# Modulation sums of a layer stack moved from TensorE to VectorE, with the attention of the layers re-staged by one step

### What is the reference?

```python
def hybrid_layer(x, mem, ...):          # twice
    z = h @ w_in
    o_a = dilated_mixer(...); o_b = moba_attn(...); o_m = memory_attn(...)
    y = gates[0] * (o_a @ w_pa) + gates[1] * (o_b @ w_pb) + gates[2] * (o_m @ w_pm)
    x = x + y @ w_o
    return x + square(relu(hm @ w_up)) @ w_down
...
def modulate(h, shift, scale):
    return h * (1 + scale[:, None, :]) + shift[:, None, :]
# shift and scale are slices of silu(c) @ w_mod + b_mod
```

### Which lines change?

Groups q = 1 and 2 of both layers (four of the six) are no longer multiplied by TensorE chunk by chunk. VectorE weighs each of a slot's four row chunks with its column of `silu(c)` and adds them (16 instructions a group, one row of the result), and TensorE then sums the partitions with four matmuls against ones. These two groups now follow units 57 and 62, not 56 and 60. The transposes of the context's second half go from behind unit 62 into the middle of unit 63. In the layers' attention, the outputs of a job come one step later, behind the transposes of the next job; scores, transposes and outputs stand together, and the gates' pieces come in one block a step, not two. In the second block's attention, the last matmul of a score takes all 128 rows, not 64, and the pieces of other work between the jobs start one job later.

```diff
-        14: (5, 0, 4), 15: (5, 4, KC)}
+MAPS = {2: (0, 0, KC), 4: (1, 0, KC), 6: (2, 0, 2), 7: (2, 2, 4), 8: (2, 4, 6), 9: (2, 6, KC), 11: (3, 0, KC), 13: (4, 0, KC),
+        15: (5, 0, 4), 16: (5, 4, KC)}
 EG = 4
...
 LO_VECTOR = [(l, u) for l in range(DEPTH) for u in SPLIT if (l == 0 and u < 2) or (u >= 50 and u % 2 == 0)]
+WEIGHED = [(0, 1), (0, 2), (1, 1), (1, 2)]
+MOD_SUMS = 48
...
     parts["sum16"] = (np.arange(16)[None, :] == p % 32)
+    parts["ones"] = np.ones((P, 32))
     parts["block4"] = (np.arange(32)[None, :] == p // 4)
...
 
-def gate_parts(j, place):
-
-    at = lambda slot: (2 * GATE_PARTS * slot + 2 * NJ + 1) // (2 * (2 * NJ + 1))
-    slot = 2 * j + place if j < NJ else 2 * NJ
-    if j == NJ and place == 0:
-        return range(0)
-    return range(at(slot), at(slot + 1))
+def sums_before(l, q):
+
+    n = WEIGHED.index((l, q))
+    return 16 * n + (3 if n == 3 else 0)
+
+
+def gate_parts(j):
+
+    at = lambda slot: (2 * GATE_PARTS * slot + NJ + 1) // (2 * (NJ + 1))
+    return range(at(j), at(j + 1))
 
...
         FULL = 8 * DEPTH
-        PJ = (0, 1, 3, 0, 1, 3)
+        PJ = (2, 1, 3, 0, 1, 3)
...
+
+        def output_of(j):
+
+            return flat[(j + 1) % 2][:, 768:768 + P]
...
             for j in range(NJ2 + 2):
-                if j == 1:
-                    pe.wait_ge(qt_v, 8)
+                if j in (1, 2):
+                    pe.wait_ge(qt_v, (6, 8)[j - 1])
                 if j in MAPS:
...
-                    pe.matmul(to, qpT[0:PE2, h, q], kpT_lo[0:PE2, :], start=False, stop=True).then_inc(s2_full, 1)
+                    pe.matmul(to, qpT[:, h, q], kpT_lo[:, :], start=False, stop=True).then_inc(s2_full, 1)
...
-            low_part(12, kpT_lo[0:PE2, :], psum[0:PE2, 2, :], kpT_hi[0:PE2, :])
+            low_part(12, kpT_lo[:, :], psum[:, 2, :], kpT_hi[:, :])
...
-                              .then_inc(mod_in, 16)
+                              .then_inc(mod_in if j < 2 else rest_in, 16)
...
-                for j in range(NJ + 1):
+                for j in range(NJ + 2):
+                    if 1 <= j <= NJ:
+                        job = JOBS[j - 1]
+                        pe.wait_ge(p_v, l * (2 * NJ) + 2 * j)
+                        if j >= 2:
+                            pe.wait_ge(t_sb, l * NJ + j - 1)
+                        for i in range(len(job["heads"]) * len(job["heads"][0][1])):
+                            last = pe.transpose(flat[2][:, i * P:(i + 1) * P], S[:, (j - 1) % 3, i * P:(i + 1) * P], ident)
+                        last.then_inc(t_full, 1)
+                    if j >= 2:
+                        job = JOBS[j - 2]
+                        n = len(job["heads"][0][1])
+                        pe.wait_ge(t_sb, l * NJ + j - 1)
+                        for i in range(n):
+                            for h, (base, blocks) in enumerate(job["heads"]):
+                                _, _, kt, (src, c0) = blocks[i]
+                                v = (z if src == "z" else kv_mem)[:, kt, c0:c0 + HD]
+                                last = pe.matmul(output_of(j - 2)[base:base + HD, :], v, PT[:, (j - 2) % 2, h * n + i, :],
+                                                 start=i == 0, stop=i == n - 1)
+                        last.then_inc(o_full, 1)
                     if j < NJ:
                         job, to = JOBS[j], scores(j)
                         q = slice(job["t"] * P, (job["t"] + 1) * P)
                         keys = kmT if job["kind"] == "memory" else qkT
+                        if j >= 3:
+                            pe.wait_ge(o_lo, l * NJ + j - 2)
                         i, bl = 0, job["heads"][0][1]
                         while i < len(bl):
                             wide = 2 if i + 1 < len(bl) and bl[i + 1][1] == bl[i][1] else 1
@@ -2264,31 +2295,9 @@
                                                  keys[rows, kc, kt * P:(kt + wide) * P], start=True, stop=True)
                             i += wide
                         last.then_inc(s_full, 1)
-                    for p in gate_parts(j, 0):
-                        gate_part(p)
-                    if j >= 1:
-                        pe.wait_ge(p_v, l * (2 * NJ) + 2 * j)
-                        job = JOBS[j - 1]
-                        if j >= 2 and len(job["heads"]) * len(job["heads"][0][1]) > 4:
-                            pe.wait_ge(o_lo, l * NJ + j - 1)
-                        for i in range(len(job["heads"]) * len(job["heads"][0][1])):
-                            last = pe.transpose(flat[2][:, i * P:(i + 1) * P], S[:, (j - 1) % 3, i * P:(i + 1) * P], ident)
-                        last.then_inc(t_full, 1)
-                    for p in gate_parts(j, 1):
-                        gate_part(p)
-                    if j >= 1:
-                        job = JOBS[j - 1]
-                        n = len(job["heads"][0][1])
-                        pe.wait_ge(t_sb, l * NJ + j)
-                        if j >= 2:
-                            pe.wait_ge(o_lo, l * NJ + j - 1)
-                        for i in range(n):
-                            for h, (base, blocks) in enumerate(job["heads"]):
-                                _, _, kt, (src, c0) = blocks[i]
-                                v = (z if src == "z" else kv_mem)[:, kt, c0:c0 + HD]
-                                last = pe.matmul(flat[2][base:base + HD, 768:768 + P], v, PT[:, (j - 1) % 2, h * n + i, :],
-                                                 start=i == 0, stop=i == n - 1)
-                        last.then_inc(o_full, 1)
+                    if j <= NJ:
+                        for p in gate_parts(j):
+                            gate_part(p)
 
...
-                        if i == 2:
+                        if i == 1:
                             pe.wait_ge(o_lo, (l + 1) * NJ)
...
+                            if t == 1 and u == UNITS1 - 1 and l + 1 == DEPTH:
+                                pe.wait_ge(mod_add, 3 * l + 3)
+                                pe.wait_ge(mod_sb, MOD_SUMS + 1)
+                                half_to_features(ctx_x, 1)
...
-                        if l + 1 == DEPTH and u == 62:
-                            pe.wait_ge(mod_add, 3 * l + 3)
-                            pe.wait_ge(mod_sb, 1)
-                            half_to_features(ctx_x, 1)
-                        if u in (52, 56, 60):
-
-                            q = (52, 56, 60).index(u)
+                        for q in range(3):
+                            if u != (52, 57, 62 if (l, 2) in WEIGHED else 60)[q]:
+                                continue
                             if q == 0:
                                 pe.wait_ge(silu_sb, 3)
                                 pe.wait_ge(u_lo, l * 8 + 8)
-                            pe.wait_ge(mod_in, l * 192 + 64 * (q + 1))
-                            for k in range(UC):
+                            pe.wait_ge(mod_in, l * 96 + 32 * (q + 1))
+                            pe.wait_ge(rest_in, 16 + l * 96 + 32 * (q + 1))
+                            if (l, q) in WEIGHED:
+                                pe.wait_ge(mod_sb, sums_before(l, q) + 16)
                                 for j in range(4):
-                                    last = pe.matmul(psum[32 * j:32 * j + 32, 4 + q, :], silu_c[:, l, k, :], mod_slot[j][:, k, :],
-                                                     start=k == 0, stop=k == UC - 1)
+                                    last = pe.matmul(psum[32 * j:32 * j + 32, 4 + q, :], const("ones"), mod_slot[j][:, UC - 1, :],
+                                                     start=True, stop=True)
+                            else:
+                                for k in range(UC):
+                                    for j in range(4):
+                                        last = pe.matmul(psum[32 * j:32 * j + 32, 4 + q, :], silu_c[:, l, k, :], mod_slot[j][:, k, :],
+                                                         start=k == 0, stop=k == UC - 1)
                             last.then_inc(mod_full, 1)
...
-                    dve.tensor_tensor(oT_lo[rows, job["out"], q], flat[2][rows, 768:768 + P], oT_hi[rows, job["out"], q].bitcast(F32),
+                    dve.tensor_tensor(oT_lo[rows, job["out"], q], output_of(i)[rows, :], oT_hi[rows, job["out"], q].bitcast(F32),
                                       ALU.subtract).then_inc(o_lo, 1)
...
+
+                def weigh_mod(q, slots, arrived, first):
+
+                    dve.wait_ge(arrived, first + l * 96 + 32 * (q + 1))
+                    if q == 1 and l == 0:
+                        dve.wait_ge(silu_sb, 3)
+                    count = sums_before(l, q) + 4 * slots[0]
+                    part = psum[:, 4 + q, :]
+                    for j in slots:
+                        for k in range(UC):
+                            own = silu_c[:, l, k, 0:1]
+                            rows = mod_slot[j][:, k, :]
+                            if count:
```

(88 more changed lines are left out.)

### What does the profiler show before the change?

How to read it: one execution, slowest core, us unless ns; L and a number is a source line. 1 busy time by engine, 2 the same in 40 slices (tenths; PEclk the granted TensorE clock), 3 DMA queues, 4 the chain that set the end, 5 groups by cost and what they waited for, 6 DMA issues and landing times.

```text
span 1627.1 us, 17968 instructions
## 1 busy us (share of the span) xinstructions
PE 1477.1 (91%) x7617; PEld 1024.8 (63%) x7617; DVE 539.2 (33%) x831; ACT 552.1 (34%) x710; POOL 643.9 (40%) x178
## 2 busy tenths in 40 slices
PE   8999999999999999999999999999996675776667
PEld 6877788877887778887788887878731121121111
DVE  4522423332352243332344876567510010000001
ACT  6356444423535644444344434474310000000000
POOL 5946687644684668774437673010000000000000
PEclk9999999999999999999999999999999899888988
DMA  8534455597553445569724443003999999999997
GB/s 287 182 116 145 156 181 181 183 366 264 169 182 117 142 156 181 181 203 388 251 95 159 154 152 121 1 14 129 400 374 422 421 421 422 421 421 421 422 421 300
DMA packets 125819, 395.42 MB, mean 243 GB/s; under 512 B 6807, under 2 KB 10708, under 8 KB 101548
## 3 DMA queue, kind: packets, MB, share of 16 engines
q1 hardware_dynamic: 123740, 388.71, 64.3%
q0 software_dynamic: 1456, 4.52, 0.8%
q10 hardware_dynamic: 544, 1.05, 0.2%
HBM read 393.19 MB, written 1.05 MB: 242 GB/s over the span
## 4 chain that ended last, share of the span: by engine, by line
PE 70%; DMA 24%; DVE 2%; ACT 2%; SPq 1%; issue 1%; POOL 0%; ACTq 0%; DVEq 0%; POOLq 0%
PE psum L2110 17%; PE psum L2112 17%; PE psum L2111 17%; DMA arena<-in_w_e_down 6%; DMA ring<-in_w_e_gate 5%; PE psum L1121 5%; DMA ring<-in_w_e_up 3%; DMA arena<-in_w_e_up 3%; DMA arena<-in_w_e_gate 3%; PE psum L1041 2%; DMA ring<-in_w_in 1%; PE psum L2377 1%; PE psum L2263 1%; PE psum L981 1%; PE psum L2289 1%; PE psum L904 1%
## 5 line engine op out<-in xcount | busy, mean ns | idle before, releaser
L620 POOL TENSOR_TENSOR ring_lo<-ring,ring_hi 128x2048 fp32r<-128x2048 f32 (+1 forms) x112 | 510.4, 4564 | 275.2 <-ACT ring_hi L600 274.9
L600 ACT ACTIVATE ring_hi<-ring 128x2048 fp32r<-128x2048 f32 (+1 forms) x127 | 239.6, 1888 | 334.2 <-DMA ring<-in_w_down 108.8
L2112 PE MATMUL psum<-ring_hi,hT_hi 128*128 128x512 f32 (+2 forms) x912 | 352.6, 387 | 0.0
L2111 PE MATMUL psum<-ring_lo,hT_hi 128*128 128x512 f32 (+2 forms) x912 | 352.0, 386 | 0.0
L2110 PE MATMUL psum<-ring_hi,hT_lo 128*128 128x512 f32 (+2 forms) x880 | 348.0, 395 | 3.3 <-POOL ring_lo L620 1.3
L1121 PE MATMUL psum<-arena 128*32 128x512 f32 x828 | 217.7, 671 | 65.8 <-DMA arena<-in_w_e_gate 24.3
L1121 PE MATMUL psum<-ring,arena 128*32 128x512 f32 x632 | 178.5, 696 | 46.3 <-DMA ring<-in_w_e_gate 18.1
L2112 PEld LDWEIGHTS psum<-ring_hi,hT_hi 128*128 128x128 f32 x912 | 171.2, 188 | 34.8
L2110 PEld LDWEIGHTS psum<-ring_hi,hT_lo 128*128 128x128 f32 x880 | 165.3, 188 | 42.9 <-issue 8.4
L2111 PEld LDWEIGHTS psum<-ring_lo,hT_hi 128*128 128x128 f32 x912 | 171.5, 188 | 31.1
L1121 PEld LDWEIGHTS psum<-arena 128*32 128x32 f32 x828 | 45.4, 120 | 173.3 <-issue 53.1
(11 more groups left out here) (431 smaller groups left out, 1851.3 us busy)
## 6 DMA issues: line engine op xcount, KB each, us to landing
ring<-in_w_in SPq DMA_DIRECT2D x59, 1024.0 KB, 5.1
arena<-in_w_e_gate SPq DMA_DIRECT2D x39, 1024.0 KB, 26.7
ring<-in_w_up SPq DMA_DIRECT2D x32, 1024.0 KB, 5.5
ring<-in_w_down SPq DMA_DIRECT2D x32, 1024.0 KB, 6.3
arena<-in_w_e_up SPq DMA_DIRECT2D x32, 1024.0 KB, 26.4
arena<-in_w_e_down SPq DMA_DIRECT2D x30, 1024.0 KB, 27.0
ring<-in_w_e_up SPq DMA_DIRECT2D x28, 1024.0 KB, 26.7
ring<-in_w_e_down SPq DMA_DIRECT2D x27, 1024.0 KB, 27.3
```

The source lines that it names most:

```text
L600: act.activation(slot_hi(u)[:, 0:c, :], slot(u)[:, 0:c, :], ACT.Copy).then_inc(hi_sb, 1)
L620: eng.tensor_tensor(slot_lo(u)[:, 0:c, :], slot(u)[:, 0:c, :], slot_hi(u)[:, 0:c, :].bitcast(F32), ALU.subtract).then_inc(done, 1)
L2111: pe.matmul(dst, hi(k0 + k), w_lo, start=False, stop=False)
L2112: last = pe.matmul(dst, hi(k0 + k), w_hi, start=False, stop=stop and k == nk - 1)
```

### What were the times without the change?

| | |
|---|---|
| median of 3 runs | 1625.16 us (1623.56 to 1625.23) |
| profiled execution | 1629.68 us, span 1627.1 us |
| busy | PE 91%, POOL 40%, ACT 34%, DVE 33% |
| granted TensorE clock | mean 0.968 of full speed; 9 tenths or more in every slice of the layers |
| data moved, 40 slices of the span | slices 25 and 26 (1017 to 1098 us): 1 and 14 GB/s; from slice 28 to 38: 374 to 422 GB/s |
| load queue waiting for TensorE (L701 on L981), one wait | 126.9 us |
| all waits of TensorE before 1100 us that the trace names | 17.1 us, of which 1.8 us L842 on VectorE's L1364 and 1.6 us L834 on L1370 |
| matmuls of a unit in a layer | one starts every 0.23 us (L2110, L2111, L2112 in turn) |

### What happened to the run time?

New time over old: 1.0041, so close to no change.

The changed kernel took 1633.34 us (median of 4 runs, 1631.45 to 1634.62) against 1625.2 us: ratio 1.0041, 95% interval 1.0029 to 1.0053. It became 0.4% slower; its profiled span is 1632.7 us against 1627.1. TensorE's busy time fell, from 1477.1 to 1465.5 us, and the span grew all the same. The two profiled executions lie 4.9 us apart (1634.62 and 1629.68 us), the medians 8.1 us, so what follows explains a part of the median's loss.

The account below looks back on a forecast made before the run. TensorE was taken to bound the kernel up to the experts. Modulation savings of 10.4 us, less 5.6 of waits, plus 3 in attention and 2.5 in the second block, made about 10 us less: 1615 us, range 1606 to 1625.

Parts of the forecast that it names:

- Attention, forecast at 3 us won: Layers' attention: 4 us from fewer matmul-kind changes and a 2.4 us wait gone, against some 3.5 us of new waits.
- 3.5 us of new waits: Layers' attention: scores have only one block of gates to become weights, and projections wait for the last outputs sooner.
- The wait at the first scores: Layers' attention: TensorE's waits there, 2.4 us in all, were to be gone.
- Fewer changes between kinds of matmuls: Layers' attention: one change less a step, estimated at 0.15 us times 26 steps, 4 us won.
- Modulation, forecast at 4.8 us won: Four modulation groups in the layers: 10.4 us of TensorE time saved, less 5.6 us of waits for VectorE.
- The saving: Modulation groups: 3.57 us of TensorE time falls to about 0.9, 2.6 us less for each of four groups.
- the wait at group q = 1: Behind unit 57: TensorE waits some 2.8 us a layer for VectorE's sums, 5.6 us in all; group q = 2 just in time.
- The second block, forecast at 2.5 us won: Second block's attention: 1.5 us from its 64-row matmuls, plus part of a 1.8 us wait.
- 64-row matmul: Second block's scores: it costs 0.09 us more than a 128-row one, 16 of them, 1.5 us.
- The wait of 1.8 us: Second block: part of this TensorE wait was to go, within the 2.5 us won there.
- That TensorE's time reaches the end: Up to the experts: their loads start only when the second block's TensorE work frees slots, so earlier savings reach the end.
- The way to a slower kernel: Low parts slow VectorE's sums to twice 0.69 us, attention stalls 0.5 us a step: about 1638 us; slower had chance 0.12.

### Why was the prediction wrong?

The forecast was 10 us faster; the kernel became 8 us slower. The main cause is the restaged attention of the layers: with its staging put back alone, the kernel took 0.9985 of the time before in place of 1.0041, 9.1 us less, and in the traces attention and projections account for 9.9 us. The second cause is that VectorE's sums came too late: with one half of them moved ahead of a low part, and the attention still restaged, the kernel took 0.9995, 7.5 us less.

- **Attention, forecast at 3 us won, lost 9.9.** The prediction weighed whether scores become weights in time, named the projections' earlier wait for the last outputs, and allowed 3.5 us of new waits in all; it did not follow the order on ScalarE, and that is the step that failed. That engine also rounds the streamed weights, and such a rounding waits for DMA. Before, an output's copy stood ahead of its step's rounding; a step later, it stands behind one. In layer 1 ScalarE stood 7.6 and 1.4 us for projection weights with the copies of the last probabilities and outputs behind it, and TensorE waited 1.1, 1.0 and 2.1 us in layer 1 and as long in layer 2, 8.3 us in all, then ran 3.4 us at 1.2 GHz in layer 1. With only the last four roundings moved behind those copies, the loss fell from 5.9 and 4.0 to 1.5 and 0.4 us and the kernel took 1.0000 of the time before. The Trainium skill's page "PSUM — Partial Sum Buffer" (section "Engine vs sequencer instructions") calls the queues of ScalarE, VectorE and GpSimd strict first in, first out; the trace agrees, with a copy at 185.62 us directly behind a rounding that had waited 1.44 us. The wait at the first scores, 1.2 us a layer, which was forecast to go, stayed as it was.
- **Fewer changes between kinds of matmuls, forecast at 4 us, gave nothing.** The gates' matmuls did take 2.0 and 2.1 us less in the two layers from start to start, just what was forecast. But the transposes of the softmax weights took 2.3 us more in each, in layer 1 6.96 against 4.67 us for 52: now the outputs' matmuls follow them directly. Before and after, for two transposes (L2275, now L2269) and what follows them, a product of the gates (L2110) and now the outputs (L2279):

```profile
144.31 0.38 PE L2275 MATMUL psum<-consts,arena 128*128 128x128 f32 x2
144.45 0.48 PE L2110 MATMUL psum<-ring_hi,hT_lo 128*128 128x512 f32 x1
```

```profile
128.96 0.38 PE L2269 MATMUL psum<-consts,arena 128*128 128x128 f32 x2
129.27 0.66 PE L2279 MATMUL psum<-arena 128*64 128x128 f32 x8
```

  The next kind starts 0.14 us after the transposes' start before, 0.31 us after it now.
- **Modulation, forecast at 4.8 us won, lost 4.6 in the trace.** The saving was right: a group takes 1.0 us, not 3.57. So, nearly, was the wait at group q = 1, forecast at 2.8 us a layer and measured at 3.3 and 2.9. What the sum left out is what such a wait can do to the clock: 6.8 us at 1.2 GHz at the one and 3.4 us behind the other, some 4.6 us lost. It also left out the second block's first products, which lost 3.6 us in this trace and 2.0 us in four other kernels of this study with sums on VectorE, but 0.5 us with all sums back on TensorE. How VectorE's sums reach them is only read, not shown by a run: the total of group q = 2 ends later, ScalarE's part of turning the context waits for it, and a rounding stands behind that. With all sums back on TensorE and the attention restaged, the kernel took 1.0041 of the time before, the same as with them on VectorE: by the whole time, moving them as it was done came out even within some 3.5 us. Put in better order on VectorE (second half of the sums ahead of a low part), the stretches with the groups became 2.8 and 3.7 us shorter than before.
- **The second block, forecast at 2.5 us won, won 9.2 in the trace.** The direction was right, the size not. The prediction priced the 64-row matmul by its duration, 499 ns against 407. What counts is from start to start. The last two matmuls of a score and the transposes behind them, before and after, both at full clock:

```profile
1028.97 0.40 PE L888 MATMUL psum<-kpT_hi,qpT 128*128 128x512 f32 x1
1029.30 0.49 PE L889 MATMUL psum<-kpT_lo,qpT 64*128 64x512 f32 x1
1029.72 0.66 PE L896 MATMUL psum<-consts,arena 128*128 128x128 f32 x4
```

```profile
1045.07 0.39 PE L898 MATMUL psum<-kpT_hi,qpT 128*128 128x512 f32 x1
1045.30 0.39 PE L899 MATMUL psum<-kpT_lo,qpT 128*128 128x512 f32 x1
1045.54 0.60 PE L906 MATMUL psum<-consts,arena 128*128 128x128 f32 x4
```

  The two took 0.75 us and now take 0.47: 0.28 us a score, 4.5 us for 16. The wait of 1.8 us that was to go in part came back as one of 2.4 us, for ScalarE in place of VectorE. A stretch of 3.4 us at 1.2 GHz in the attention is gone too (1.7 us), and that is luck as far as the traces show: three of the seven with this part of the change have such a stretch there, at the 2.4 us. And 3.3 us more came from a stretch behind the attention that no longer ran at 1.2 GHz, in all seven. Alone, this part made the kernel 0.3% faster (interval 0.2 to 0.4%, 3 to 7 us). What keeps the clock up behind the attention is not settled; TensorE's waits ahead of that stretch are the same, 0.3 and 0.7 us.
- **That TensorE's time reaches the end held.** The experts started 5.8 us later, and the span grew by 5.6 us.
- The way to a slower kernel that was named, VectorE's sums slowed to twice 0.69 us and attention stalled at every step, did not come: each instruction of the sums took 0.79 us from start to start, and attention's new waits stand at three places near its end.

Waits between engines thus cost twice in this trace, once as themselves and once as clock: four falls in the layers and right behind them, some 8 us, where the kernel before had none up to 1009 us. That falls come at waits is shown by the eight traces: from 30 us to the end of the second block's attention the clock fell 17 times, each time within 1.5 us of the end of a TensorE wait of 1.8 to 3.7 us. But at 13 other waits of 1.8 to 3.3 us it did not fall, so which wait is followed by one differs from trace to trace. With idle matmuls put ahead of two waits a layer TensorE had full speed behind all four; what that is worth is not shown, since those matmuls ran longer than the waits and the kernel took 1.0081 of the time before.

### What carries over to other kernels?

When work is moved a step in a software pipeline, read the order of every engine that it passes, and ask which instruction of that queue waits for a transfer: anything short that is put behind it inherits the wait. Price a new wait of TensorE in a busy stretch of matmuls with what the clock may take behind it, here from nothing to nearly as much as the wait itself; and price a matmul by the distance to its neighbours, not by its duration. Moving a sum off TensorE pays only if the other engine ends before TensorE arrives; look for idle time in its timeline ahead of the instruction that the sum stands behind (here VectorE stood idle for 7.9 us ahead of the low part).

### What did the hardware show that was not expected?

- Waits of TensorE of nearly the same length had different ends: behind 2.07 us (layer 1's projections) the clock fell for 3.4 us, behind 2.01 us (layer 2's) it did not; at 3.32 us it fell for 6.8 us, behind 2.91 us for 3.4 us. In two other runs (the attention put back; four roundings moved) it did not fall behind 3.28 and 3.25 us of the same wait for layer 2's sums that took 2.91 us here.
- A float32 matmul over 64 rows among matmuls over 128 rows costs its neighbours too: the one ahead of it started 0.33 us before it, not 0.23, and the transposes behind it 0.42 us after it, not 0.24.
- Transposes followed directly by the outputs' float32 matmuls (128x128 against 64 columns) held TensorE some 0.17 us longer than transposes followed by the gates' products of rounded weights (512 columns wide): 0.31 against 0.14 us for two. Whether the kind or the shape does it is not shown.
